# First weight tile of the layers loaded at the end of the routed part, and two residual tiles handled before the last down blocks

### What is the reference?

```python
# first block, its end
x = x + gt2 * moe_ffn(modulate(rmsnorm(x, g_ffn[l]), sh2, sc2), ...)
...
return rmsnorm(x, g_final)

# one layer, run twice
h = rms_norm(x, attn_pre_g) * (1.0 + scale1) + shift1
proj = h @ w_in
...
x = x + gate1 * rms_norm(y, attn_post_g)
h = rms_norm(x, mlp_pre_g) * (1.0 + scale2) + shift2
y = jnp.square(jax.nn.relu(h @ mlp_w1)) @ mlp_w2
return x + gate2 * rms_norm(y, mlp_post_g)
```

### What was edited?

The buffer `xn` of `moe` and slot 0 of the ring of `layers` become one buffer `early` of the program, which outlives `moe`. SyncE issues the first weight tile of layer 0 into it in `moe`, behind the four loads of the experts' rows, and `layers` doesn't issue it again. Between the layers, and at the end of the second, VectorE takes `back2.sums` and `back2.dve` of tiles 0 and 1 right after the block "12" of the down product, ahead of "u3", "22" and "21"; in the front of layer 1 also `norm1.dve` of both tiles goes ahead of "21", `norm1.squares(1)` goes ahead of the squares of tiles 2 and 3 on ScalarE, and GpSimd's steps follow that order.

```diff
@@ -1544,7 +1544,7 @@
 
 
 def moe(nc, X, mod, b_mod, g_ffn, router_w, router_bias, w_gate, w_up, w_down, s_gate, s_up, s_down,
-        g_final, consts):
+        g_final, consts, XN, tile_src, tile_dst, tile_loaded):
     pe_, act_, dve_, pool_ = nc.tensor, nc.scalar, nc.vector, nc.gpsimd
     h_rows = nc.dram_tensor("h_rows", [T, D], F32).ap()
     y_rows = nc.dram_tensor("y_rows", [T * 8, D], F32).ap()
@@ -1557,7 +1557,6 @@
 
         HT = sb("hT", KD * T)
         SH = sb("shared", NT * D)
-        XN = sb("xn", NT * D)
         W = sb("w", 3 * 6144)
         GY = sb("rows_io", 2 * RING_IO * D)
         GA, YB = GY[:, 0:RING_IO * D], GY[:, RING_IO * D:2 * RING_IO * D]
@@ -2324,6 +2323,7 @@
             rows = y_rows.rearrange("(t p k) d -> t p k d", p=P, k=8)
             for t in range(NT):
                 sp.dma_start(yk[t], rows[t, :, 0:TOP6, :]).then_inc(y_loaded[t].sem, y_loaded[t].up(16))
+            sp.dma_start(tile_dst, tile_src).then_inc(tile_loaded.sem, tile_loaded.up(16))
 
         def combine_pe():
             pe_.wait_ge(diags.sem, NT * N_PE)
@@ -2525,7 +2525,7 @@
 NAMES = ("mod_b", "post1_g", "post2_g", "pre1_g", "pre2_g", "w_in", "wa2", "ba", "lq1", "lk1", "lq2", "lk2", "hn_g", "w_out", "w1", "w2")
 
 
-def layers(nc, X, x_out, c_2, positions, mods, next_mod_w, params, consts):
+def layers(nc, X, x_out, c_2, positions, mods, next_mod_w, params, consts, first_ring, first_loaded):
     pe_, act_, dve_, pool_ = nc.tensor, nc.scalar, nc.vector, nc.gpsimd
     NL = len(params)
     with Scope(nc) as ctx:
@@ -2540,7 +2540,7 @@
 
         HT = sb("hT", KD * T)
         AR = sb("arena", PW * NT + 12 * T)
-        ring = sb("ring", RING * 8 * 512)
+        ring = sb("ring", (RING - 1) * 8 * 512)
         PN = sb("pT_notsel", 4096)
         SM = sb("work", 2048)
         K = sb("consts", K_COLS)
@@ -2612,13 +2612,16 @@
 
         tiles = [t for p in params for t in tiles_of(p)]
         PER = len(tiles) // NL
-        w_loaded = [sig(f"w_loaded{r}") for r in range(RING)]
+        w_loaded = [first_loaded] + [sig(f"w_loaded{r}") for r in range(1, RING)]
+        ctx.sems.append(first_loaded.sem)
         w_used = sig("w_used")
         taken, owed = [0], [0]
 
         def slot(n):
             k, w = tiles[n].shape[1], tiles[n].shape[2]
-            return ring[:, (n % RING) * 4096:(n % RING) * 4096 + k * w].rearrange("p (k n) -> p k n", k=k)
+            o = (n % RING - 1) * 4096
+            tile = first_ring[:, 0:k * w] if n % RING == 0 else ring[:, o:o + k * w]
+            return tile.rearrange("p (k n) -> p k n", k=k)
 
         def take(hold=False):
 
@@ -4115,12 +4118,12 @@
                 back2.half_squares(0, 1)
                 back2.half_squares(1, 1)
                 norm1.squares(0, back2.added, back2.added.at(1))
+                norm1.squares(1, back2.added, back2.added.at(2))
                 back2.half_squares(2, 1)
                 back2.half_squares(3, 1)
-                norm1.squares(1, back2.added, back2.added.at(2))
                 norm1.low_act(0)
+                norm1.low_act(1)
                 norm1.squares(2, back2.added, back2.added.at(3))
-                norm1.low_act(1)
                 norm1.squares(3, back2.added, back2.added.at(4))
             first_act(0, 0)
             first_act(0, 1)
@@ -4238,24 +4241,24 @@
                 lam_dve(0)
             else:
                 down_out_dve("12", 1)
+                back2.sums(0)
+                back2.sums(1)
+                back2.dve(0)
+                back2.dve(1)
                 vectors_dve(l)
                 lam_dve(l)
-                back2.sums(0)
-                back2.sums(1)
                 down_out_dve("u3", 1)
                 down_out_dve("22", 1)
-                back2.dve(0)
+                for t in range(2):
+                    norm1.dve(t)
                 down_out_dve("21", 1)
-                back2.dve(1)
                 back2.sums(2)
                 back2.sums(3)
-                for t in range(2):
-                    norm1.dve(t)
+                norm1.high_dve(0)
                 back2.dve(2)
-                norm1.high_dve(0)
+                norm1.high_dve(1)
                 back2.dve(3)
                 norm1.dve(2)
-                norm1.high_dve(1)
                 norm1.dve(3)
             norm1.high_dve(2)
             norm1.high_dve(3)
@@ -4354,9 +4357,10 @@
                 back2.pool(0)
                 back2.pool(1)
                 norm1.pool(0)
+                norm1.pool(1)
                 back2.pool(2)
                 back2.pool(3)
-                for t in range(1, NT):
+                for t in range(2, NT):
                     norm1.pool(t)
 
         def gpsimd_attention(l):
@@ -4400,7 +4404,8 @@
                     sp.dma_start(K[:, K_MASK:K_INV], consts[:, K_MASK:K_INV]).then_inc(ld_const.sem, ld_const.up(16))
                 if n >= RING:
                     sp.wait_ge(w_used.sem, n - RING + 1)
-                sp.dma_start(slot(n), tiles[n]).then_inc(w_loaded[n % RING].sem, w_loaded[n % RING].up(16))
+                if n > 0:
+                    sp.dma_start(slot(n), tiles[n]).then_inc(w_loaded[n % RING].sem, w_loaded[n % RING].up(16))
                 if l >= 1 and r == 2:
                     sp.wait_ge(back2.added.sem, NT * l)
                     gate_sp(sp, l, 0)
@@ -4453,13 +4458,18 @@
                a["w_out"][0], a["dn_conv_w"][0], a["dn_a_log"][0], a["dn_dt_bias"][0], a["dn_norm_g"][0], a["cf_dw_w"][0],
                a["cf_dw_b"][0], a["cf_ln_g"][0], a["cf_ln_b"][0],
                a["c_2"][0], a["mod_w_2"][0], mod_later, consts_a)
-        moe(nc, X, mod_later[D:4 * D], a["b_mod"][0], a["g_ffn"][0], a["router_w"][0], a["router_bias"][0],
-            a["exp_w_gate"][0], a["exp_w_up"][0], a["exp_w_down"][0], a["sh_w_gate"][0], a["sh_w_up"][0], a["sh_w_down"][0],
-            a["g_final"], consts_b)
         params = [dict(zip(NAMES, [a[name + "_2"][l] for name in (
             "mod_b", "attn_post_g", "mlp_post_g", "attn_pre_g", "mlp_pre_g", "w_in", "gla_wa2", "gla_ba",
             "lam_q1", "lam_k1", "lam_q2", "lam_k2", "head_norm_g", "w_out", "mlp_w1", "mlp_w2")])) for l in range(2)]
-        layers(nc, X, out[0], a["c_2"][0], a["positions_2"][0], (mod_later[4 * D:], mod_next), a["mod_w_2"][1], params, consts_c)
+        early = ctx.enter_context(nc.sbuf_tensor("early", [P, 4096], F32))
+        ctx.sems = []
+        early_loaded = Signal(ctx, nc, "early_loaded")
+        first_tile = params[0]["w_in"].rearrange("(k p) n -> p k n", p=P)[:, :, SEGS[0][0]:SEGS[0][1]]
+        early_tile = early[:, 0:KD * (SEGS[0][1] - SEGS[0][0])].rearrange("p (k n) -> p k n", k=KD)
+        moe(nc, X, mod_later[D:4 * D], a["b_mod"][0], a["g_ffn"][0], a["router_w"][0], a["router_bias"][0],
+            a["exp_w_gate"][0], a["exp_w_up"][0], a["exp_w_down"][0], a["sh_w_gate"][0], a["sh_w_up"][0], a["sh_w_down"][0],
+            a["g_final"], consts_b, early, first_tile, early_tile, early_loaded)
+        layers(nc, X, out[0], a["c_2"][0], a["positions_2"][0], (mod_later[4 * D:], mod_next), a["mod_w_2"][1], params, consts_c, early, early_loaded)
 
 
 # ---- launch: one core; inputs and outputs as the reference has them ----
```

### What does the profiler show before the change?

The page is one execution under the profiler, slowest core; times in us unless marked ns, Lnnn a source line. Parts: engine busy times, 40 slices in busy tenths (PEclk is TensorE's granted clock), DMA queues, the critical chain, the costliest instruction groups (busy, mean ns, idle before and its releaser), DMA issues.

```text
span 3097.2 us, 40524 instructions
## 1 busy us (share of the span) xinstructions
PE 2766.5 (89%) x16475; PEld 1792.2 (58%) x16475; DVE 1321.6 (43%) x2714; ACT 675.7 (22%) x1536; POOL 245.4 (8%) x368
## 2 busy tenths in 40 slices
PE   5998888899788898669888999999999879899998
PEld 3546788454333333334455568888744545588887
DVE  3644455452111111155643557754448345433343
ACT  2134222111011111022310433310122214333100
POOL 0000000001111111112010011100011100100000
PEclk9999899999899999889989999999999989999999
DMA  6104344167999998551101026532121010122320
GB/s 225 55 28 168 135 166 151 43 273 308 420 389 396 419 395 349 191 239 42 42 27 55 28 96 218 217 127 99 52 107 42 28 55 28 55 82 82 112 99 28
DMA packets 146814, 469.88 MB, mean 152 GB/s; under 512 B 15389, under 2 KB 28731, under 8 KB 120519
## 3 DMA queue, kind: packets, MB, share of 16 engines
q1 hardware_dynamic: 126468, 416.19, 35.3%
q0 software_dynamic: 18912, 50.36, 4.4%
q10 hardware_dynamic: 1251, 0.77, 0.1%
HBM read 460.90 MB, written 26.28 MB: 157 GB/s over the span
## 4 chain that ended last, share of the span: by engine, by line
PE 43%; DVE 8%; ACT 2%; issue 1%; POOL 0%; DMA 0%; SPq 0%; DVEq 0%; ACTq 0%; POOLq 0%
PE ps_l L2634 37%; PE ps_l L3152 2%; DVE pT_notsel_l L3129 1%; DVE small_l L3127 1%; PE ps_l L76 1%; PE ps_l L3354 1%; DVE pT_notsel_l L3119 1%; DVE small_l L3471 0%; PE ps_l L3234 0%; PE ps_l L159 0%; DVE pT_notsel_l L2877 0%; ACT work_l L3215 0%; PE ps_l L3806 0%; DVE x L2879 0%; ACT arena_l L2969 0%
## 5 line engine op out<-in xcount | busy, mean ns | idle before, releaser
L2634 PE MATMUL ps_l<-ring_l,hT_l 128*128 128x512 f32 (+3 forms) x1536 | 593.1, 530 | 30.7 <-ACT arena_l L2969 13.1
L2634 PEld LDWEIGHTS ps_l<-ring_l,hT_l 128*128 128x128 f32 x1536 | 290.2, 199 | 244.5 <-issue 178.6
L2147 PE MATMUL ps_m<-w_m,gatheredT_m 128*64 128x512 f32 (+1 forms) x784 | 295.2, 649 | 55.7 <-issue 52.9
L2634 PE MATMUL ps_l<-hT_l,ring_l 128*128 128x256 f32 (+1 forms) x1088 | 267.4, 397 | 4.2 <-ACT gla_l L2971 1.4
L2634 PEld LDWEIGHTS ps_l<-hT_l,ring_l 128*128 128x128 f32 x1088 | 208.5, 193 | 45.6 <-issue 10.1
L2634 PE MATMUL ps_l<-ring_l,arena_l 128*128 128x256 f32 x1024 | 224.3, 379 | 0.7 <-ACT arena_l L168 0.7
L2147 PEld LDWEIGHTS ps_m<-w_m,gatheredT_m 128*64 128x64 f32 (+1 forms) x784 | 103.6, 165 | 186.0 <-issue 182.2
L2634 PEld LDWEIGHTS ps_l<-ring_l,arena_l 128*128 128x128 f32 x1024 | 194.4, 190 | 28.0 <-ACT arena_l L168 1.6
L2266 DVE TENSOR_TENSOR silu_m<-silu_m,ps_m 128x256 f32<-128x256 f32 x42 | 17.7, 421 | 368.6 <-ACT silu_m L2216 368.4
L369 PE MATMUL ps_a<-arena_a,ring_a 128*128 128x512 f32 (+2 forms) x496 | 169.7, 518 | 0.9 <-DVE arena_a L516 0.9
L2147 PE MATMUL ps_m<-hT_m,gatheredT_m 128*64 128x512 f32 (+1 forms) x272 | 131.5, 640 | 11.5 <-issue 11.2
(11 more groups left out here) (596 smaller groups left out, 4035.2 us busy)
## 6 DMA issues: line engine op xcount, KB each, us to landing
ring_l<-in_mlp_w SPq DMA_DIRECT2D x32, 2048.0 KB, 8.1
w_m<-in_exp_w_gate SPq DMA_DIRECT2D x49, 1024.0 KB
w_m<-in_exp_w_up SPq DMA_DIRECT2D x49, 1024.0 KB
w_m<-in_exp_w_down SPq DMA_DIRECT2D x49, 1024.0 KB
ring_a<-in_mod_w SPq DMA_DIRECT2D x12, 2048.0 KB, 8.8
pT_notsel_l<-in_mod_w POOLq DMA_DIRECT2D x24, 1024.0 KB, 5.7
ring_a<-in_w_mod SPq DMA_DIRECT2D x9, 2048.0 KB, 9.1
hT_m<-in_exp_w_gate SPq DMA_DIRECT2D x17, 1024.0 KB
```

Source lines behind the costliest of these rows:

```text
L2147: mm = pe_.matmul(PS[h * rows:(h + 1) * rows, 2, :], hg[s % 2][:, k, h * rows:(h + 1) * rows], gu_w[w][:, k, :, :], start=k == 0, stop=k = ...
L2634: mm = pe_.matmul(out, lhsT, rhs, start=start, stop=stop, **group)
```

### How long did it take before?

| what | value |
|---|---|
| time, median of 3 runs (lowest, highest) | 3089.07 us (3086.66, 3090.19) |
| profiled execution, its own time | 3099.04 us, of which the span shown is 3097.2 us |
| busy share of the span: TensorE matmul, VectorE, ScalarE, GpSimd | 89%, 43%, 22%, 8% |
| mean granted TensorE clock of the span | 0.952 of full speed |
| granted clock from 1370 to 1375 us, 1375 to 1380, 1380 to 1385 | 0.78, 0.53, 1.00 |
| granted clock from 2229 to 2237 us, 2237 to 2243, 2243 to 2248 | 0.96, 0.50, 0.64 |
| DMA from 1310 to 1330 us, 1330 to 1340, 1340 to 1362 | 429 to 433 GB/s, 320, 0 |
| first tile of x by the first two weight tiles, layer 0 and layer 1 | 15.69 us and 14.98 us |
| second tile of x by the same two weight tiles, layer 1 | 12.99 us |

### What did the forecast say?

The prediction took TensorE to bound the kernel and summed gains at the layers' start, between the layers and at the end: 5 + 8.5 + 2 = 15.5 us, giving 3073.5 us, between 3067 and 3081.

### Faster or slower?

About level: a run takes 0.45% less time than it did.

| | before | after |
|---|---|---|
| time, median of 6 runs (lowest, highest) | 3091.07 us (3086.66, 3099.98) | 3077.85 us (3073.83, 3082.71) |
| ratio, with its 95% interval | | 0.9955 [0.9939, 0.9971] |
| span shown in the profile | 3097.2 us | 3080.9 us |
| mean granted TensorE clock | 0.952 | 0.956 |

The kernel is 13.2 us faster by the medians, and 9 to 19 us by the interval. The page of after shows the same work in a shorter span: TensorE is as busy as before (2765.1 us, against 2766.5).

What follows compares the result with a forecast made beforehand.

Steps and rivals of the forecast that it cites:

- First weight tile behind the expert rows: Start of the layers: with the tile issued behind the expert rows' loads, the first product starts 5 us earlier.
- just as it is needed: Start of the layers: the second weight tile still lands around 1378, when needed, so no more gain was taken.
- Adds and norms ahead of the last down blocks: Between the layers: tiles 0 and 1 finish before 2231.5, so the product starts near 2236 instead of 2243.11: 7 us.
- 1.5 us of clock at the same place: Between the layers: without the long idle the clock stays high; the product takes nearer 13 us than 14.98: 1.5 us.
- The end: Kernel's tail: two tiles' scaling leaves it, so tile 2 starts near 3085.7 instead of 3087.68: 2 us.
- Work behind these points should move along: Rest of the layers: later work starts from TensorE's results, so the gains persist, 15.5 us in all.
- The feared way to a slower kernel: Early tile delays the combine by 5 us, adds hold VectorE past the last down blocks: about 3096 us; slower 0.03.
- the first term: Start of the layers: the product no longer waits for the first weight tile, 5 us.
- the second: Between the layers: 7 us from the product's earlier start plus 1.5 us from a higher clock, 8.5 us together.

### Why was the prediction right on the time, and where its steps missed?

By the traces, the main cause of the gain is that TensorE no longer waits for things that can be had earlier: 4.9 us for the first weight tile of the layers, 7.3 us for the residual adds and norms between the layers, and 2.1 us of tail behind the last matmul. With the early tile alone the stretch around the start of the layers took 23.5 us instead of 30.8; with the new order alone the one between the layers took 27.6 instead of 35.0 and the end 24.9 instead of 27.1. The three save 16.8 us, 3.9 us are lost again in the attention of layer 1, and 12.9 remain. Measured were 13.2 us, from 3091.07 to 3077.85 (ratio 0.9955, between 0.9939 and 0.9971), and 8.7 us when both kernels were run again. The forecast was 15.5 us and 3073.5, with a range of 3067 to 3081 that holds the result. The time of the runs doesn't confirm each part: the new order alone was 3.7 us faster (ratio 0.9983, between 0.9969 and 0.9997), the early tile alone 0.7 us (0.9992, between 0.9980 and 1.0004) where its trace shows 7.3; why its runs show so much less is open.

- **First weight tile behind the expert rows, forecast 5 us: the mechanism was right, the size too small.** The start of the product moved by 4.9 us as forecast, and the rows weren't delayed: the last of their loads took 31.9 us to land in the kernels before and after. What was left out is the clock. Before, TensorE idled 5.64 us for the tile, and the product behind it took 15.5 us from its start to that of the next work, its first 5 us at a granted clock of 0.51; now it waits 0.8 us and the product takes 13.1. With 44 added transposes filling that wait in the kernel before, and the tile as late as ever, it took 13.1 too. The Trainium skill ("TensorE: Matmul & The Clock Gate", section "HAM oscillation — how this bites in real kernels") describes the same for waits on DMA between groups of matmuls: the next group starts at the low clock. The trace of before agrees, with its wait of 5.64 us and the clock of 0.51 behind it. The forecast named this effect between the layers and forgot it here, where it was worth 2.4 us.
- **The second weight tile "just as it is needed":** it was there without a wait. Issued at 1364.99 us, it was multiplied from 1373.33 on, right behind the first. In two later traces its weight load waited 0.24 and 0.43 us for it, so it does come only just in time.
- **Adds and norms ahead of the last down blocks, forecast 7 us for the earlier start: right.** The first product of layer 1 starts 11.1 us behind the start of the last down blocks of layer 0 instead of 18.4, 7.3 us earlier; the inserted adds held up none of the down blocks, which took 7.17 us in both kernels.
- **1.5 us of clock at the same place: missed.** The product took 14.76 us after and 14.81 before. The clock fell behind the remaining wait of 2.19 us, to a mean of 0.58 in the product's first 4 us; with 18 added transposes filling that wait the product took 13.06, and the stretch between the layers 25.9 us instead of 27.6. I took only a long idle time to matter.
- **The end, forecast 2 us: right.** From VectorE's handling of block "12" of the last layer to the end of the span passed 24.9 us instead of 27.1.
- **"Work behind these points should move along": missed by 3.9 us.** The stretch from layer 1's second product to the last down outputs took 810.3 to 810.5 us in all four kernels with the old order and 812.6 to 814.5 in all seven traces with the new one. The first difference lies 103.4 us behind that product in the kernels before and after, with the same instructions and waits on TensorE ahead of it: behind a wait of 1.09 us the granted clock falls after the change (0.83 over 5 us) and not before (1.00). Later it falls once more, and stays low longer at a third place. The same page of the Trainium skill (section "A second HAM failure mode: psum-queue depth-cycling") tells of short idle times between groups of matmuls that make the clock go back and forth; the runs agree that a fall can follow a wait as short as 1.09 us, and show that behind the same 1.09 us there need be none. What brings this about isn't settled: with 3.5 us of transposes added ahead of layer 1's second product the stretch stayed at 814.3 us (and at 810.3 with the old order), with idle times of 4.7 and 8.5 us put back ahead of layer 1's first product it stayed at 814.5 and 814.3, and only filling the 2.19 us wait took one of the falls away (812.6). These runs moved the attention later by 3.3 to 6.9 us or earlier by 1.7, so the new order may act through the place in time alone. In layer 0, which it doesn't touch, the stretch from the second product to the last down blocks took 832.0 us in one execution of the changed kernel and 828.3 in another.
- **The feared way to a slower kernel,** rows delayed by the early tile and down blocks held up by the adds, didn't occur in any trace.

That the gain came out within 2.3 us of the forecast (13.2 against 15.5 us) in spite of these misses is partly cancellation, and so partly luck: 2.3 us more in the first term, 1.2 less in the second, 3.9 given back.

### What carries over to other kernels?

Count a removed wait of TensorE twice: the wait itself, and the clock of what follows it, in the row of the product behind; here the second part was 2.4 us on a wait of 4.9, and nothing between the layers, where 2.2 us of waiting stayed. A load whose address is known can be issued behind the last traffic of the stage before, if its buffer outlives that stage: here it cost the other loads nothing. After a reordering, compare the stretches that were not touched as well: here the clock took back a quarter of the gain there.

### What did the runs show of the hardware that was not expected?

- Waits of 0.80 to 0.92 us ahead of the first product of the layers left TensorE at full clock in the seven traces with the early tile; a wait of 2.19 us ahead of layer 1's first product did not in any of the four traces with it, and cost 1.7 us. Longer idle times cost 0.5 to 0.8 us more there: the product took 14.8 us behind 2.19 us, 15.5 and 15.3 behind 4.7 and 8.5, and 14.8 before the change, when TensorE had idled 5.19 and then 1.99 us ahead of it.
- One wait of 1.09 us in the attention was followed by a fall of the clock in six traces of the new order, and by none in the four of the old one and in the one with the wait between the layers filled, with the same instructions on TensorE around it. Whether the order of the work or its place in time decides isn't shown.
- In layer 0, which the new order doesn't touch, the stretch from the second product to the last down blocks took 828.2 to 828.4 us in three traces, 831.8 to 832.1 in seven and 833.7 in one: falls of the clock that come and go between executions even of the same kernel. The 833.7 us belong to the kernel before with its first wait filled, where the layer's work starts 2.5 us earlier in the stage.
